# Retention on one core: query products of eight sequences summed by parity on two column halves, key products in pairs on two row halves

**Profiler page.** One profiled execution on the slowest core, in us unless ns is written; L12 is line 12 of the kernel. 1 busy time (PEld: TensorE's weight loads), 2 busy tenths in 40 slices (PEclk: granted clock), 3 DMA queues, 4 the chain that ended last, 5 costly groups with the idle time before them and its releaser, 6 DMA issues.

```text
span 2389.5 us, 29643 instructions
## 1 busy us (share of the span) xinstructions
PE 1832.7 (77%) x10264; PEld 1019.9 (43%) x10264; DVE 1526.0 (64%) x3507; ACT 998.5 (42%) x2544; POOL 670.2 (28%) x608
## 2 busy tenths in 40 slices
PE   7988799888697688888888887676666666666665
PEld 5765786665596445555544443331111111111110
DVE  3137453288454677777778876677666676666754
ACT  3231223121244455665545654445443444344443
POOL 0023000000000343344433344334434443434432
PEclk9989899899898899999998998877776666676766
DMA  5230522222753799999999999999999999999996
GB/s 161 79 115 9 178 71 71 73 76 101 241 169 105 286 415 415 415 415 414 413 405 416 411 407 418 418 419 417 420 421 420 417 416 417 420 421 417 410 421 271
DMA packets 168059, 741.01 MB, mean 310 GB/s; under 512 B 15985, under 2 KB 46773, under 8 KB 94056
## 3 DMA queue, kind: packets, MB, share of 16 engines
q0 software_dynamic: 82944, 604.02, 61.2%
q1 hardware_dynamic: 84968, 135.14, 16.8%
HBM read 719.55 MB, written 16.66 MB: 308 GB/s over the span
## 4 chain that ended last, share of the span: by engine, by line
DMA 38%; PE 15%; ACT 7%; DVE 5%; issue 2%; POOL 0%; ACTq 0%; POOLq 0%; DVEq 0%
DMA lower<-in_experts,upper 37%; PE bank L2349 8%; PE bank L1880 6%; DVE lower L2197 3%; DMA upper<-in_experts,upper 1%; ACT upper L2272 1%; ACT L2265 1%; ACT upper L2268 1%; PE bank L1877 1%; ACT upper L2265 1%; ACT L2251 1%; ACT upper_w_split L1674 0%; DVE upper_w_split L1759 0%; DVE lower L2212 0%; DVE upper L2197 0%
## 5 line engine op out<-in xcount | busy, mean ns | idle before, releaser
L2349 PE MATMUL bank<-lower,upper 64*64 64x512 f32 x4016 | 709.5, 792 | 351.6 <-ACT upper L2272 349.8
L2197 DVE SCALAR_TENSOR_TENSOR lower<-lower 128x1024 f32<-128x1024 f32 x502 | 614.2, 1224 | 330.0 <-DMA lower<-in_experts,upper 328.8
L2125 POOL DMA_INDIRECT lower<-in_experts,upper x502 | 550.5, 1097 | 784.0 <-PE bank L2349 757.7
L2349 PEld LDWEIGHTS bank<-lower,upper 64*64 64x64 f32 x4016 | 128.6, 158 | 814.9 <-ACT upper L2272 772.9
L1880 PEld LDWEIGHTS bank<-upper_x_split,upper_w_split 128*128 128x128 f32 x2688 | 392.3, 202 | 190.4 <-issue 113.4
L1880 PE MATMUL bank<-upper_x_split,upper_w_split 128*128 128x320 f32 (+1 forms) x2688 | 434.7, 317 | 49.8 <-DVE upper_w_split L1759 38.1
L2265 ACT ACTIVATE upper<-upper 128x1 f32<-128x1 f32 x576 | 115.5, 201 | 607.5 <-DVE lower L2197 519.3
L2125 POOL DMA_INDIRECT upper<-in_experts,upper x74 | 82.8, 1119 | 733.8 <-DVE upper L2179 585.5
L269 PE MATMUL bank<-upper_w_split,upper_x_split 128*128 128x512 f32 (+1 forms) x912 | 216.4, 399 | 11.2 <-DVE upper_w_split L251 11.2
L2272 ACT ACTIVATE upper<-lower,upper 128x64 f32<-128x64 f32 x576 | 200.4, 348 | 19.1
L269 PEld LDWEIGHTS bank<-upper_w_split,upper_x_split 128*128 128x128 f32 (+1 forms) x912 | 167.3, 185 | 59.2 <-DVE upper_w_split L251 13.8
(11 more groups left out here) (261 smaller groups left out, 1822.7 us busy)
## 6 DMA issues: line engine op xcount, KB each, us to landing
upper<-in_w_in SPq DMA_DIRECT2D x40, 512.0 KB, 3.7
lower<-in_w_pq SPq DMA_DIRECT2D x64, 256.0 KB, 7.4
lower<-in_w_in SPq DMA_DIRECT2D x64, 256.0 KB, 8.3
lower<-in_w_in SPq DMA_DIRECT2D x24, 512.0 KB, 3.6
upper<-in_state_C SPq DMA_DIRECT2D x8, 1024.0 KB, 7.6
out_C_s<-upper SPq DMA_DIRECT2D x16, 512.0 KB, 4.1
lower<-in_experts,upper POOLq DMA_INDIRECT x502, 16.0
lower<-in_x_prompt SPq DMA_DIRECT2D x8, 512.0 KB, 8.1
```

Of the source, the lines that this page charges most:

```text
L2125: pool.indirect_dma_start(ring[place(n)], None, I["experts"], bass.IndirectOffsetOnAxis(numbers[:, g, k:k + 1], 0)).then_inc(arrived[place ...
L2197: dve.scalar_tensor_tensor(out=u, in0=u, scalar=1.0, in1=xn2[:, tile_of(g), :], op0=ALU.mult, op1=ALU.mult, accum_out=dots[:, g % 2, k:k + ...
L2349: ins = pe.matmul(sums_of(c)[i][j * QUAD:(j + 1) * QUAD, :], diag[half, n % NDIAG, :], ring[place(n)][half, D + j * GRP:D + (j + 1) * GRP] ...
```

**Starting point.**

| what | value |
|---|---|
| time, median of three | 2391.21 us |
| profiled execution: its own time | 2391.32 us |
| its span | 2389.5 us |
| TensorE matmul busy | 1832.7 us, 77% of the span |
| VectorE busy | 1526.0 us, 64% |
| ScalarE busy | 998.5 us, 42% |
| granted TensorE clock, mean over the span | 0.842 |
| the chain that ended last: DMA into the expert buffers | 37% |

**Task.**

```python
def step(S, inp):                                  # one chunk of L tokens, all sequences b and heads h
    qi, ki, vi = inp
    sc = jnp.einsum('bhtd,bhsd->bhts', qi, ki) * dmat[None]
    inner = jnp.einsum('bhts,bhsv->bhtv', sc, vi)
    cross = jnp.einsum('bhtd,bhdv->bhtv', qi, S) * q_dec[None, :, :, None]
    S_new = c_dec[None, :, None, None] * S + jnp.einsum('bhsd,bhsv->bhdv', ki * k_dec[None, :, :, None], vi)
    return S_new, inner + cross
```

**Change tried.** The 8 query products of a head are dealt by parity: even sequences stay on output rows 0 to 63, odd ones go to rows 64 to 127 of the same bank, so that even and odd products use different column halves of the array. VectorE adds the lower to the upper half before the head norm. The keys and the values of the sample tile are each held twice, on rows 0 to 63 and 64 to 127 (the values by a DMA at the start of the block, the keys by a VectorE copy); `kz` then holds an even sequence on the upper and an odd one on the lower rows, and the products of a pair use different row halves of the array and write different banks. The masking instructions of the keys are 128 x 512 in place of 64 x 1024.

```diff
+    t["batch_pairs"] = (lane % NS // TS == 2 * np.arange(NB // 2)[None, :] + lane // NS).astype(np.float32)
...
-    kz = A.take(H, NB, DK)
+    kz = A.take(H, NB // 2, DK)
...
         @block.sync
+            values = proj[:, NCH, 2 * QK_R:2 * QK_R + V_R]
+            sp.dma_start(values[NS:P], values[0:NS]).then_inc(v_twice, 16)
...
             def mask_k(c):
                     dve.wait_ge(kd_out, c + 1)
+                    dve.tensor_copy(kd[n:P], kd[0:n]).then_inc(kd_twice, 1)
+                    dve.wait_ge(kd_twice, 1)
                     for h in range(H):
-                        dve.tensor_tensor(kz[0:n, h], mid(kd[0:n, h, :], NB, n, NB, DK),
-                                          bc(T["batch_rows"][0:n], n, NB, DK), ALU.mult).then_inc(masked, 1)
+                        dve.tensor_tensor(kz[:, h], mid(kd[:, h, :], NB // 2, P, NB // 2, DK),
+                                          bc(T["batch_pairs"], P, NB // 2, DK), ALU.mult).then_inc(masked, 1)
...
             def new_states(c):
-                            src = kv_banks(u)[j // 2][:, (j % 2) * DV:(j % 2 + 1) * DV]
+                            src = kv_banks(u)[j % 2][:, (j // 2) * DV:(j // 2 + 1) * DV]
...
             def head_norm(c):
                 dve.wait_ge(y_out, 2 * (c + 1))
+                if c == NCH:
+                    for j in range(2):
+                        ins = dve.tensor_tensor(yc[:, 2 * j:2 * j + 2], yc[:, 2 * j:2 * j + 2],
+                                                bank[3 + j][n:P, :].rearrange("p (h v) -> p h v", h=2), ALU.add)
+                    chain.then(ins)
...
             def outputs_of(c):
                     if sample:
+                        odd = bank[3 + h // 2][n:P, (h % 2) * DV:(h % 2 + 1) * DV]
                         for b in range(NB):
-                            ins = pe.matmul(out, qz[:, h, b], SS[:, h, b], start=False, stop=b == NB - 1)
+                            ins = pe.matmul(odd if b % 2 else out, qz[:, h, b], SS[:, h, b], start=b == 1, stop=b >= NB - 2)
...
             def state_products(c):
                     pe.wait_ge(masked, 2 * H)
+                    pe.wait_ge(v_twice, 16)
...
-                            ins = pe.matmul(kv_banks(u)[j // 2][:, (j % 2) * DV:(j % 2 + 1) * DV], kz[0:n, h, b],
-                                            proj[0:n, c, 2 * QK_R + h * DV:2 * QK_R + (h + 1) * DV], start=True, stop=True)
+                            lanes = slice(b % 2 * n, (b % 2 + 1) * n)
+                            ins = pe.matmul(kv_banks(u)[j % 2][:, (j // 2) * DV:(j // 2 + 1) * DV], kz[lanes, h, b // 2],
+                                            proj[lanes, c, 2 * QK_R + h * DV:2 * QK_R + (h + 1) * DV], start=True, stop=True)
```

More of the change, by code:

```diff
@@ L112, in _tables @@
     t["ident"] = np.eye(P)
+    lane = np.arange(P)[:, None]
+    t["batch_pairs"] = (lane % NS // TS == 2 * np.arange(NB // 2)[None, :] + lane // NS).astype(np.float32)
     t["fold2"] = np.concatenate([np.concatenate([np.eye(NS), np.eye(NS)], 0), np.zeros((P, P - NS))], 1)
@@ L542, in retention @@
     masked, stored = sem("p2_masked"), sem("p2_stored")
+    v_twice, kd_twice = sem("p2_v_twice"), sem("p2_kd_twice")
     UNITS = 2 * H
```

**Forecast.** TensorE was taken to set the pace, with VectorE taking over for the keys. Gains of 7.5 us (queries) and 3 us (keys) less 1.4 us (additions) gave 9 us: 2382 us, 8 in 10 between 2378 and 2386.5.

**After the run.** The edit hardly moved the run time (-0.26%).

| | before | after |
|---|---|---|
| median of nine runs each | 2392.92 us | 2386.90 us (2383.90 to 2390.77) |
| ratio after to before | 1 | 0.9974, 95% interval 0.9966 to 0.9982 |
| profiled execution: its own time | 2391.32 us | 2384.23 us |
| its span | 2389.5 us | 2382.4 us |
| retention block in it | 98.5 us | 89.3 us |

The kernel is faster by about 6 us (0.26%, interval 4.3 to 8.1 us). In the two traces the retention block is 9.2 us shorter, and the span 7.1 us.

What follows compares the result with a forecast made beforehand.

Steps and rivals of the forecast that it cites:

- the expert products on quarters of the array: Expert stage: 4016 products of 792 ns keep TensorE busy only 709.5 us, 177 ns each, so two halves should overlap too.
- The query products: Sample's query stretch in the retention block: 10 instructions a head in place of 18, ending some 7.5 us earlier.
- Adding the halves: Two VectorE additions ahead of the head norm, on the path: twice 0.69 us, 1.4 us lost.
- the 9 forecast: Retention block: 7.5 + 3 - 1.4 = 9 us gained.
- The key term: Sample's key stretch: VectorE becomes the limit, 1.2 us plus 8 units of 1.41 us, 12.7 against 15.6 us, gain 3 us.
- The copies and masks: Copies of keys and values and narrower masks in the retention block: fall beside the query products and cost nothing.
- so they start 9 us earlier; the expert stage, held by gathers, moves as a whole: Behind the retention block: later stages all wait for its end, so the whole gains the same 9 us, giving 2382 us.

**Why the prediction was right for the stage and wrong for the whole.**

**The main cause.** The kernel is faster because products on two halves of TensorE's array overlap. The 16 query instructions of a head take 1.95 us with neighbours on different halves, 2.86 us when each half's products are issued one after the other, and 3.67 us on one half. The key products and the additions that follow them fit into 12.0 us instead of 15.6. Together this made the retention block 9.2 us shorter. The whole gained only 6.0 us by the medians, because the stages behind the block, in which no code differs, did not keep their length.

With the query halves alone the block was 4.3 us shorter, with the key halves alone 2.9, with both 9.2. The parts sum to 7.2 only, and the rest is the clock again: in the traces of the two parts TensorE's granted clock from 54 to 62 us behind the block's start was 0.57, where the kernels before and after had 0.79, and the last query product came 1.1 us later from the block's start than in the kernel after, and 0.9 us later than in the kernel before. The stretches themselves (10.9 us for the queries, 11.9 for the keys) are within 0.3 us of those in the full kernel.

The Trainium skill's page "TensorEngine Tiling (Array Packing)", section "Key Properties", says that different tiles can load weights and multiply in parallel. The trace agrees: 64 query products of 433 ns each lie in 9.1 us of busy time, where 64 of 406 ns on one half had taken 16.0. The prediction had taken this overlap from the expert products on quarters of the array.

**The stage: its mechanism was right, and two errors of size cancelled.** The query products were to end 7.5 us earlier; that stretch went from 17.5 to 10.6 us, 6.9, because each of the four heads gave 1.7 us, the first one at half clock too (4.96 to 3.23 us). The key products were to bring 3 us with VectorE as the new limit; their stretch went from 15.6 to 12.0 us, 3.7. Adding the halves was to cost 1.4 us and cost 1.3. The retention block went from 98.5 to 89.3 us: 9.2 us, against the 9 forecast, and that it fits so closely is in part luck. The key term was too small because an addition by VectorE shows as 415 ns, while 32 of them in a row take 10.69 us, 334 ns each: the start of one lies under the end of the one before, and 11.3 us had been taken from stretches of four. In the one trace of the same kernel with 12 columns of zeros added to the table of constants the block took 90.2 us, 8.3 less than before.

**The copies and masks: right.** They were to cost nothing. The copy of the keys and its masks were done at 222.1 us in the trace, first used at 228.17, and the part of the block ahead of the first query product lasts 57.1 us in both traces.

**The step that failed: "so they start 9 us earlier; the expert stage, held by gathers, moves as a whole".** The expert stage does: from its first dot product to the end it takes 1587.3 to 1588.2 us in the traces of eight kernels, one each. The stages between don't, and the forecast put nothing down for them. From the end of the retention block to the first dot product of the experts the eight traces read as follows, in us. Useless work stands for VectorE additions whose result nothing uses, put ahead of the block's last steps.

| kernel | that stretch | of it at 1.2 GHz | TensorE busy in it |
|---|---|---|---|
| before | 545.5 | 112.0 | 449.7 |
| after, with 1.9 us of useless work in the block | 546.2 | 109.3 | 448.7 |
| before, with 1.2 us of useless work in the block | 546.7 | 113.7 | 449.8 |
| after | 546.8 | 113.8 | 449.6 |
| key halves alone | 548.4 | 122.3 | 453.9 |
| after, each half's products issued one after the other | 551.0 | 120.9 | 454.7 |
| query halves alone | 551.1 | 121.0 | 453.9 |
| after, with 12 columns of zeros in the table | 551.6 | 121.5 | 454.0 |

The code of this stretch is the same in all of them, and VectorE is busy in it for 286.0 to 286.1 us in all of them. What differs is how long TensorE's clock stands at its lower level of 1.2 GHz, and where. The four short stretches have 109 to 114 us of it, the four long ones 121 to 122; within the two groups the order is not strict.

The first place is the start of the mLSTM projection: TensorE has been waiting for the block's end and the weights, starts at 1.2 GHz, and runs so for 3.5 us in the kernel before and for 5.4 us in the kernel after. The rows show a stretch, its length, the busy us with instructions in brackets of TensorE, its weight loads, VectorE, ScalarE and GpSimd, then the granted clock (0.50 is 1.2 GHz), the DMA share and GB/s. First the kernel before:

```profile
265.40:268.90 3.50, 3.50 (x15) 3.50 (x16) 2.24 (x2) 0.00 (x0) 0.00 (x0) 0.51 0.66 163
268.90:272.00 3.10, 3.10 (x25) 3.10 (x25) 0.00 (x0) 0.00 (x0) 0.00 (x0) 1.00 1.00 184
```

Then the kernel after, which starts at 257.25:

```profile
257.00:260.00 3.00, 2.75 (x11) 2.78 (x12) 2.51 (x3) 0.00 (x0) 0.00 (x0) 0.50 0.56 162
260.00:263.00 3.00, 3.00 (x15) 3.00 (x15) 0.00 (x0) 0.00 (x0) 0.00 (x0) 0.56 0.98 205
263.00:266.00 3.00, 3.00 (x25) 3.00 (x24) 0.00 (x0) 0.00 (x0) 0.00 (x0) 1.00 0.59 129
```

Three microseconds hold 15 matmuls at a clock of 0.56 and 25 at 1.00. The second place is 80 thin products of 8 columns, for the gates, in the same stage. During them the clock falls although TensorE shows no idle time: it was low from 350.8 to 361.0 us in the kernel before, and from 341.1 to 354.8 in the kernel after. One row each of the timelines (start and length in us) of the kernel before, of the kernel after, and of the kernel after with useless work:

```profile
345.50 10.67 PE L989 MATMUL bank<-upper,lower 128*128 128x8 f32 x80
```

```profile
338.23 12.80 PE L1004 MATMUL bank<-upper,lower 128*128 128x8 f32 x80
```

```profile
340.04 13.42 PE L1007 MATMUL bank<-upper,lower 128*128 128x8 f32 x80
```

Such places give back as well as take. Counted from the end of the block, the same matmul comes 1.3 us later in the kernel after than in the kernel before once the first place is passed, and 2.9 us later behind the gates. Some 490 us behind the block it is 0.2 us later, as the kernel before ran at 1.2 GHz from 729.7 to 736.5 us and the kernel after at 2.4 GHz through the same work; at the first dot product it is 1.3 us later again. The kernel with zeros in the table lost the same 2.9 us up to the gates, 2.9 more between 350 and 400 us, and had nothing given back.

So the two traces explain 2 of the 9 us as 0.65 lost ahead of the block and 1.35 behind it. The page "TensorE: Matmul & The Clock Gate", section "What's actually happening", of the Trainium skill says that the number of matmuls issued slowly after a start varies between runs of one kernel. Here 3.5 to 6.0 us at the low clock were seen at this one start, in eight kernels with one trace each, so no run here shows it for one and the same kernel.

**What stays open.** The medians give 6.0 us with an interval up to 8.1; with zeros in the table the gain was 6.6 by the medians (0.9956 to 0.9978). Whether the part of the 9.2 us that is missing there is a fixed loss or the spread of these places isn't settled. The traces speak for the spread: identical code lost 1.35 us behind the block in one of the fastest executions of the kernel after, and 6.1 us in the slowest with zeros in the table. Moving the end of the block by 1.2 us in the kernel before cost 3.0 us (1.2 to 5.5), and moving it by 1.9 us in the kernel after cost about 2 us by the medians, with intervals that overlap, so no simple rule of place was found. The late rise at the first start is not tied to the change: it came in the kernel before too, with 1.2 us of work added.

**The level and the range.** The kernel before had a median of 2391.21 us in three runs, on which the forecast of 2382 was built, and 2392.92 us in nine. That is 1.7 us of the miss of 4.9; the rest is the 3 us between the block's gain and the whole's. The range ended at 2386.5, and the median is 2386.9, so either part alone would have left it inside. The terms of the block came out within 0.7 us; the range had too little room for the stages behind, where identical code spreads over 6 us.

**What to carry to other kernels.**

Two runs of small products that use half the array each can be overlapped by giving neighbours in the order of issue different row or column halves. Interleave them: with the eight instructions of one half ahead of the eight of the other only four pairs overlapped, and a head took 2.86 us instead of 1.95. Then look for the engine that takes over: here the key products halved, but the stretch shrank only to VectorE's additions. When a gain of some microseconds lies far ahead of the end of a long kernel, count it as given in the stage and as uncertain by a few microseconds at the end: the places behind it where TensorE ran at the low clock moved from trace to trace, and their sum by 6 us.

**What was not expected of the hardware.**

- VectorE's additions with one operand in PSUM show 411 to 415 ns each, but run at 334 ns from start to start when 32 stand in a row.
- TensorE's clock fell to 1.2 GHz during 80 products of 8 columns with no idle time shown; the same 80 took 10.67 to 13.42 us.
- With eight instructions of one half issued ahead of eight of the other, the first of the second half started beside the fifth of the first, and the 16 took 2.86 us and not the 3.5 that an overlap at the turn alone would give.
- An instruction of 1.22 us on the path cost 3.0 us by the medians (1.2 to 5.5 by the interval).
